# Six tiles of the scale section multiplied on TensorE, and odd activation tiles finished by VectorE

## The chip, the cores and the metric

The kernel runs on one Trainium2 chip, as one program on 8 cores. The cores exchange nothing: each computes its own part of the output and reads its own stream of weights. The time is the device time of the slowest core, in microseconds (us). Four engines compute on each core: TensorE (PE in the profile; its weight loads are PEld), VectorE (DVE), ScalarE (ACT) and GpSimd (POOL). SyncE (SP) issues the transfers of the weight stream.

## The reference, cut to what matters

The input is x (512 tokens by 2048 columns, fp32) and a conditioning vector c (2048). The layer first makes six vectors of 2048 numbers from c:

```
mod = jnp.dot(jax.nn.silu(c), w_ada) + b_ada          # (2048) @ (2048 x 12288)
shift1, scale1, gate1, shift2, scale2, gate2 = split(mod, 6)
h = rms_norm(x, norm1_w) * (1.0 + scale1) + shift1
proj = jnp.dot(h, w_in)
```

After that come two branches on proj (a gated DeltaNet and a windowed attention), their merge and output projection, and an MLP on a second normalised activation. All of them need h, so all of them wait for shift1 and scale1. A matrix of 2048 x 2048 fp32 is needed for each of the two vectors: 16 tiles of 128 rows by 2048 columns, 1 MB each.

## The kernel before, in words

**The stream.** SP (L396 and on) issues one ordered list of 1 MB tiles, `PLAN`. Its first 32 entries are tiles 0 to 31 of w_ada ("ada" tiles): 0 to 15 are the shift section, 16 to 31 the scale section. Then come two weight tiles, W0 and W1, then W2 and W3 and three ada tiles of the next section, and so on. The tiles land in a ring of four buffers, `raw`; entry n uses the buffer of entry n-4. So before SP issues entry n it waits until entry n-4 has been read: for an ada tile by the counter `ada_step`, which VectorE raises, and for a weight tile by `lo_done`. SP works through the list in order, so an entry that waits holds back all those behind it.

**Shift and scale.** Each ada tile holds 128 rows of w_ada. VectorE multiplies it by its 128 values of silu(c), one a partition, and adds it to `ada_acc` (128 x 2048): L908 for the first tile of a section, L911 for the other 15. When a section is through, TensorE sums over the partitions (`ada_sum`, L1385): 16 times, a 128 x 128 part of `ada_acc` is the stationary operand and one column of ones the moving one, and the result is one column of PSUM bank 7. The trace shows each of these fp32 matmuls as two, so 32 a section. VectorE adds the bias (L950) and, for the scale, makes `gain` = (1 + scale) * norm weight (L969). Between the tiles of the scale section VectorE also multiplies the 16 tiles of x by 1/rms (L962).

**The activation.** ScalarE then walks over the 16 tiles k of x: `scaled` = x * gain + shift (L552, fp32), and `act_hi` = `scaled` rounded to fp32r (L554). VectorE makes `act_lo` = `scaled` - `act_hi` (L974). TensorE uses both: every product is made of three matmuls, hi*hi, hi*lo and lo*hi (L1354 to L1356). A weight tile is split in the same way, in two pieces: ScalarE makes `w_hi` (L525) and VectorE `w_lo` (L933). There are four buffers of pieces, so piece q waits for TensorE to have used piece q-4 (`piece_used`). ScalarE splits W2 after k = 11 and W3 after k = 15; VectorE splits W1 ahead of k = 3 and W2 ahead of k = 12.

**The first projection** (TensorE, the loop over W0 to W3) needs, for tile k, nine matmuls of 512 columns: three for each of three groups of tokens. W4 to W7 follow with twelve matmuls each, and then a product with a small matrix, whose load GpSimd issues once all `act_hi` and `act_lo` are made.

Of the kernel before, what the change touches and what calls it, by code (L numbers as in the profile page):

```python
# [10 lines left out]
ACT = mybir.ActivationFunctionType  # L11
ALU = mybir.AluOpType
# [5 lines left out]
KT = D // P  # L18
# [30 lines left out]
PIECE = SLOT // 2  # L49
ADA_SECTIONS = 6  # L50
N_ADA = (ADA_SECTIONS - 1) * KT + KT // HALVES
W_SWKV, W_SWQ = 0, 4
W_DN = W_SWQ + 8
W_Z = W_DN + 3 * HEADS
# [56 lines left out]
C_COL, BADA, N1W, N2W, CONVW = 0, 16, 104, 120, 136  # L111
# [5 lines left out]
SH1, SC1, GA1, SH2, SC2, GA2 = (KT * n for n in range(6))  # L117
# [5 lines left out]
def hybrid_block_kernel(nc, wstream, mostream, adastream, adalast, wsmall, xT, params, unit_le, unit_masks, own_keep, att_mask, rope, ident_in, outT):  # L123
# [19 lines left out]
    raw = [r(f"raw{b}", [P, SLOT]) for b in range(4)]  # L143
# [4 lines left out]
    ada_acc = [r(f"ada_acc{b}", [P, SLOT]) for b in range(2)]  # L148
    par = r("par", [P, N_PAR])
    ones = r("ones", [P, P])  # L150
    ident = r("ident", [P, P])
    le = r("le", [P, UNITS, P])
    csilu = r("csilu", [P, KT])
    mod = r("mod", [P, 6 * KT])
    gain = r("gain", [P, 2, KT])
# [6 lines left out]
    act_hi = r("act_hi", [P, KT, TOKENS], FP32R)  # L162
# [7 lines left out]
    xs = r("xs", [P, KT, TOKENS])  # L170
    rstd = r("rstd", [P, TOKENS])
    scaled = [r(f"scaled{b}", [P, TOKENS]) for b in range(4)]
# [105 lines left out]
    bank = [ctx.enter_context(nc.psum_tensor(f"bank{n}", [P, 512], FP32)) for n in range(8)]  # L278
    dn_d = nc.dram_tensor("dn_d", [3 * HEADS, P, SEQ], FP32)

    def sem(name):
        return ctx.enter_context(nc.semaphore(name))

    def sems(name, n):
# [3 lines left out]
    raw_full = sems("raw_full", 8)  # L288
    par_in, x_in, le_in, sp_in, att_in, head_in, dm_in, xown_in, out_stored = (
        sem(n) for n in ("par_in", "x_in", "le_in", "sp_in", "att_in", "head_in", "dm_in", "xown_in", "out_stored"))  # L290
    conv_stored = sems("conv_stored", 2)

    hi_done, lo_done, piece_used, ada_step, ada_summed, mod_done = (sem(n) for n in ("hi_done", "lo_done", "piece_used", "ada_step", "ada_summed", "mod_done"))

    c_silu, ones_set, sq_done, sq_used, ln_done, rstd_done, x_scaled, gain_done, scaled_done, hi_made, lo_made = (
        sem(n) for n in ("c_silu", "ones_set", "sq_done", "sq_used", "ln_done", "rstd_done", "x_scaled", "gain_done", "scaled_done", "hi_made", "lo_made"))

# [33 lines left out]
    POS_ADA = {i: n for n, (kind, i) in enumerate(PLAN) if kind == "ada"}  # L331
# [17 lines left out]
    def buffer(pos):  # L349

        return BUFFER[pos]

    def landed(pos):

        return LANDED[pos]

    def part(t, c):
        return t[:, c * P:(c + 1) * P]

# [37 lines left out]
    @block.sync  # L397
    def _(sp):
        sp.dma_start(par[:, :], params).then_inc(par_in, 16)
        for n, (kind, i) in enumerate(PLAN):  # L400

            if n == EARLY:
                sp.wait_ge(ada_summed, ADA_SECTIONS - 1)
            elif n == EARLY + 1:
                sp.wait_ge(n_made, 3 * PAIRS)
                sp.wait_ge(v_turned, 2 * PAIRS)
            elif n == WIDE:
                sp.wait_ge(ada_summed, ADA_SECTIONS)
            elif n == WIDE + 1:
                sp.wait_ge(o_lo, PAIRS)  # L410
            if REUSES[n] is not None:
                before, j = PLAN[REUSES[n]]
                if before == "w":
                    sp.wait_ge(lo_done, 2 * j + 2)
                else:
                    sp.wait_ge(ada_step, j + 1)
            if kind == "w":
                src = w_source(i)
            elif i < 5 * KT:
                src = adastream[i]  # L420
            else:
                src = adalast[i - 5 * KT]
            sp.dma_start(raw[buffer(n)][:, :], src).then_inc(raw_full[buffer(n)], 16)

        for b in range(2):
            sp.wait_ge(out_done, b + 1)
            n = KT // HALVES // 2
            sp.dma_start(outT[b * n * P:(b + 1) * n * P, :].rearrange("(a p) n -> p a n", p=P), out_t[:, b * n:(b + 1) * n, :]).then_inc(out_stored, 16)
        sp.wait_ge(out_stored, 32)
# [84 lines left out]
    def _(act):  # L514
# [34 lines left out]
        for k in range(KT):  # L549
            if k >= 4:  # L550
                act.wait_ge(lo_made, k - 3)
            act.activation(scaled[k % 4][:, :], xs[:, k, :], ACT.Identity, bias=mod[:, SH1 + k:SH1 + k + 1], scale=gain[:, 0, k:k + 1]).then_inc(scaled_done, 1)  # L552
            act.wait_ge(scaled_done, k + 1)
            act.activation(act_hi[:, k, :], scaled[k % 4][:, :], ACT.Copy).then_inc(hi_made, 1)  # L554
            if k == 11:
                split_hi(2)

# [339 lines left out]
    def _(dve):  # L897
        cursor = [0]

        def ada(i):  # L900

            pos, section, m = POS_ADA[i], min(i // KT, 5), i % KT
            dve.wait_ge(raw_full[buffer(pos)], landed(pos))
            acc, src = ada_acc[section % 2], raw[buffer(pos)]
            if m == 0 and section >= 2:
                dve.wait_ge(ada_summed, section - 1)
            if m == 0:
                dve.tensor_scalar(acc[:, :], src[:, :], csilu[:, 0:1], None, ALU.mult).then_inc(ada_step, 1)  # L908
            else:
                dve.wait_ge(ada_step, i)  # L910
                dve.scalar_tensor_tensor(out=acc[:, :], in0=src[:, :], scalar=csilu[:, m:m + 1], in1=acc[:, :], op0=ALU.mult, op1=ALU.add).then_inc(ada_step, 1)  # L911

        def ada_half(i, t):

            pos, section, m = POS_ADA[i], min(i // KT, 5), i % KT
            acc, src = ada_acc[section % 2], raw[buffer(pos)]
            dve.wait_ge(raw_full[buffer(pos)], landed(pos))
            col = csilu[:, 2 * m + t:2 * m + t + 1] if section == 5 else csilu[:, m:m + 1]
            cols = slice(t * DH, (t + 1) * DH)
            if m == 0:  # L920
                dve.wait_ge(ada_summed, section - 1)
                last = dve.tensor_scalar(acc[:, cols], src[:, cols], col, None, ALU.mult)
            else:
                dve.wait_ge(ada_step, i)
                last = dve.scalar_tensor_tensor(out=acc[:, cols], in0=src[:, cols], scalar=col, in1=acc[:, cols], op0=ALU.mult, op1=ALU.add)
            if t:
                last.then_inc(ada_step, 1)
# [7 lines left out]
        def stream_to(w):  # L935

            while cursor[0] <= POS_W[w]:
                kind, i = PLAN[cursor[0]]
                if kind == "ada":
                    ada(i)  # L940
                else:
                    split_lo_piece(2 * i)
                    split_lo_piece(2 * i + 1)
                cursor[0] += 1

        def ada_finish(section):
            n = KT if section < 5 else KT // HALVES
            at = slice(KT * section, KT * section + n)
            dve.wait_ge(ada_summed, section + 1)
            dve.tensor_tensor(mod[:, at], bank[7][:, at], par[:, BADA + KT * section:BADA + KT * section + n], ALU.add).then_inc(mod_done, 1)  # L950

        dve.wait_ge(par_in, 16)
        dve.wait_ge(c_silu, 1)
        for i in range(2 * KT):
            ada(i)
            if i == KT:
                dve.wait_ge(rstd_done, 1)
                ada_finish(0)
            if i >= KT:

                k = i - KT
                dve.tensor_tensor(xs[:, k, :], xs[:, k, :], rstd[:, :], ALU.mult).then_inc(x_scaled, 1)  # L962
# [7 lines left out]
        for k in range(KT):  # L970
            if k in (3, 12):
                stream_to(1 + k // 12)
            dve.wait_ge(hi_made, k + 1)
            dve.tensor_tensor(act_lo[:, k, :], scaled[k % 4][:, :], act_hi[:, k, :].bitcast(FP32), ALU.subtract).then_inc(lo_made, 1)  # L974

# [31 lines left out]
        for i, (x, cs) in enumerate(((x1, cos), (x2, sin), (x2, cos), (x1, sin))):  # L1007
            n = qk(dve.tensor_tensor(rot[:, i, :, :], x, cs, ALU.mult))
# [281 lines left out]
        for n in range(4):  # L1290
            stream_to(W_OUT + 4 * n + (5 if n < 3 else 4))
            dve.wait_ge(wo_turned, n + 1)
            for j in range(4):
                k = 4 * n + j
# [56 lines left out]
    def _(pe):  # L1351
# [23 lines left out]

        def ada_sum(section):
            n = KT if section < 5 else KT // HALVES
            pe.wait_ge(ada_step, KT * (section + 1) if section < 5 else N_ADA)
            if section:

                pe.wait_ge(mod_done, section)
            acc = ada_acc[section % 2]
            for j in range(n):
                at = bank[7][:, KT * section + j:KT * section + j + 1]
                last = pe.matmul(at, part(acc, j), ones[:, 0:1], start=True, stop=section < 5)  # L1385
                if section == 5:
                    last = pe.matmul(at, acc[:, DH + j * P:DH + (j + 1) * P], ones[:, 0:1], start=False, stop=True)
            last.then_inc(ada_summed, 1)
# [10 lines left out]
                last = pe.matmul(bank[n][:, 0:PAIR_TOKENS], ones[:, :], sq[k % 2][:, n * PAIR_TOKENS:(n + 1) * PAIR_TOKENS], start=k == 0, stop=k == KT - 1)  # L1399
            last.then_inc(sq_used, 1)  # L1400
        ada_sum(0)
        ada_sum(1)


        for j in range(4):
# [608 lines left out]
```

## Time and profile before

| | |
|---|---|
| median of 3 runs | 1268.02 us (1265.75 to 1271.26) |
| profiled execution | 1270.48 us, span of its slowest core (core 2) 1268.6 us |
| spans of the 8 cores | 1254.5 to 1268.6 us |
| busy, core 2 | PE 1101.6, PEld 952.4, DVE 969.6, ACT 711.2, POOL 168.2 us |
| DMA | 325.43 MB, mean 257 GB/s |

The span runs from a core's first to its last instruction; the device time of the same execution is 1.9 us longer. Busy times are those of single engines beside each other and don't add up to the span. All times in the rows below are microseconds from the start of the span, unless they are marked ns.

### The profile page before, as it was taken

The numbers are of one execution on the slowest core, as the hardware profiler recorded it, in microseconds if no ns is written. First come the engines' busy times: TensorE is split into PE (matmuls) and PEld (weight loads), VectorE is DVE, ScalarE is ACT, GpSimd is POOL, SyncE is SP. The second block draws the span as 40 slices with busy tenths as digits, with TensorE's granted clock in tenths as the row PEclk, the third lists the DMA queues.
The fourth block names the chain that finished last, engine by engine and source line by source line (L and its number), as shares of the span: only waits on it lengthen the run. The fifth ranks groups of instructions, "written<-read, shape, count | busy, mean of one in ns | idle before, by whom it ended". The sixth has DMA issues, their size and how long they took to land.

```text
span 1268.6 us, 16432 instructions; the slowest of 8 cores (1254.5 to 1268.6 us)
## 1 busy us (share of the span) xinstructions
PE 1101.6 (87%) x6486; PEld 952.4 (75%) x6486; DVE 969.6 (76%) x1151; ACT 711.2 (56%) x1035; POOL 168.2 (13%) x191
## 2 busy tenths in 40 slices
PE   0330899999999999898898998989997999999998
PEld 0230678999999997797787987968775777777776
DVE  2579675889868865686787677868978889888886
ACT  0220754454444447656556566557757777777675
POOL 0000000023211112350431512500000000000000
PEclk9965799799989998899999999999998999999999
DMA  9999587599768858546355362579997899999995
GB/s 271 319 313 324 192 273 247 194 277 299 256 214 281 273 193 251 188 155 226 122 208 196 134 232 100 179 253 297 342 340 272 287 335 345 327 340 341 327 340 198
DMA packets 48316, 325.43 MB, mean 257 GB/s; under 512 B 5648, under 2 KB 6672, under 8 KB 10864
## 3 DMA queue, kind: packets, MB, share of 16 engines
q1 hardware_dynamic: 43248, 307.11, 72.4%
q0 software_dynamic: 4992, 17.27, 4.5%
q8 instruction: 51, 0.84, 0.3%
q14 instruction: 25, 0.20, 0.1%
HBM read 319.12 MB, written 5.24 MB: 256 GB/s over the span
## 4 chain that ended last, share of the span: by engine, by line
PE 57%; DMA 18%; DVE 16%; ACT 7%; issue 3%; SPq 0%; DVEq 0%; ACTq 0%; POOLq 0%
PE bank L1354 14%; PE bank L1356 14%; PE bank L1355 13%; DMA raw<-in_wstream_dram 7%; DMA raw<-in_adastream_dram 7%; DVE w_lo L933 6%; PE bank L1630 3%; PE bank L1636 3%; ACT w_hi L525 3%; DMA raw<-in_mostream_dram 3%; DVE ada_acc L911 3%; PE bank L1385 2%; PE bank L1614 2%; ACT scaled L552 1%; DMA raw_acc<-in_wstream_dram 1%
## 5 line engine op out<-in xcount | busy, mean ns | idle before, releaser
L933 DVE TENSOR_TENSOR w_lo<-raw,w_hi 128x1024 fp32r<-128x1024 f32 x276 | 330.9, 1231 | 88.5 <-ACT w_hi L525 85.8
L525 ACT ACTIVATE w_hi<-raw 128x1024 fp32r<-128x1024 f32 x276 | 283.6, 1056 | 131.6 <-DMA raw<-in_wstream_dram 91.0
L1354 PE MATMUL bank<-w_hi,h_hi 128*128 128x512 f32 x416 | 182.3, 438 | 14.7 <-DVE w_lo L933 10.9
L1354 PE MATMUL bank<-act_hi,w_hi 128*128 128x264 f32 (+1 forms) x640 | 189.0, 295 | 2.2 <-DVE w_lo L933 2.2
L1356 PE MATMUL bank<-act_lo,w_hi 128*128 128x264 f32 (+1 forms) x640 | 185.6, 290 | 0.0
L1355 PE MATMUL bank<-act_hi,w_lo 128*128 128x264 f32 (+1 forms) x640 | 185.3, 289 | 0.0
L911 DVE SCALAR_TENSOR_TENSOR ada_acc<-raw,csilu,ada_acc 128x2048 f32<-128x2048 f32 x63 | 148.0, 2349 | 34.5 <-DMA raw<-in_adastream_dram 33.1
L1355 PE MATMUL bank<-w_hi,h_lo 128*128 128x512 f32 x416 | 169.2, 407 | 0.0
L1356 PE MATMUL bank<-w_lo,h_hi 128*128 128x512 f32 x416 | 169.1, 407 | 0.0
L1354 PEld LDWEIGHTS bank<-act_hi,w_hi 128*128 128x128 f32 x640 | 126.2, 197 | 3.6 <-issue 2.8
L1355 PEld LDWEIGHTS bank<-act_hi,w_lo 128*128 128x128 f32 x640 | 126.4, 197 | 1.1 <-issue 0.3
L1356 PEld LDWEIGHTS bank<-act_lo,w_hi 128*128 128x128 f32 x640 | 125.8, 197 | 0.0
L505 POOL TENSOR_TENSOR a_lvl<-amat,joins 128x384 f32<-128x384 f32 (+1 forms) x72 | 101.5, 1431 | 132.4 <-DVE Tm L1170 84.1
L1354 PEld LDWEIGHTS bank<-w_hi,h_hi 128*128 128x128 f32 x416 | 81.6, 196 | 40.5 <-DVE w_lo L933 17.4
L1356 PEld LDWEIGHTS bank<-w_lo,h_hi 128*128 128x128 f32 x416 | 81.2, 195 | 19.9
L1355 PEld LDWEIGHTS bank<-w_hi,h_lo 128*128 128x128 f32 x416 | 81.9, 197 | 14.0 <-issue 0.2
L933 DVE TENSOR_TENSOR w_lo<-raw_acc,w_hi 128x1024 fp32r<-128x1024 f32 x66 | 78.3, 1221 | 9.4 <-ACT w_hi L525 8.6
L933 DVE TENSOR_TENSOR w_lo<-raw_late,w_hi 128x1024 fp32r<-128x1024 f32 x66 | 78.5, 1221 | 8.1 <-ACT w_hi L525 7.2
L525 ACT ACTIVATE w_hi<-raw_late 128x1024 fp32r<-128x1024 f32 x66 | 68.1, 1056 | 19.4 <-PE bank L1356 14.0
L1385 PE MATMUL bank<-ones,ada_acc 128*128 128x1 f32 x176 | 30.1, 300 | 54.5 <-DVE ada_acc L911 54.5
L525 ACT ACTIVATE w_hi<-raw_acc 128x1024 fp32r<-128x1024 f32 x66 | 67.8, 1054 | 15.3 <-PE bank L1356 8.2
L1385 PEld LDWEIGHTS bank<-ones,ada_acc 128*128 128x128 f32 x176 | 29.7, 262 | 55.3 <-DVE ada_acc L911 55.0
(296 smaller groups left out, 1987.1 us busy)
## 6 DMA issues: line engine op xcount, KB each, us to landing
raw<-in_wstream_dram SPq DMA_DIRECT2D x123, 1024.0 KB, 9.8
raw<-in_adastream_dram SPq DMA_DIRECT2D x80, 1024.0 KB, 8.9
raw_acc<-in_wstream_dram SPq DMA_DIRECT2D x25, 1024.0 KB, 16.2
raw_late<-in_wstream_dram SPq DMA_DIRECT2D x24, 1024.0 KB, 16.8
raw<-in_mostream_dram SPq DMA_DIRECT2D x15, 1024.0 KB, 14.8
raw_late<-in_mostream_dram SPq DMA_DIRECT2D x9, 1024.0 KB, 18.3
raw<-in_adalast_dram SPq DMA_DIRECT2D x8, 1024.0 KB, 5.9
raw_acc<-in_mostream_dram SPq DMA_DIRECT2D x8, 1024.0 KB, 16.2
```

Source lines behind the costliest of these rows:

```text
L505: pool.tensor_tensor(a_lvl[b][:, :, :], amat[b][:, :, :], joins[:, lvl, :].unsqueeze(1).to_broadcast([P, batch_n[b], P]), ALU.mult).then_i ...
L525: act.activation(w_hi[q % 4][:, :], raw[buffer(pos)][:, half * PIECE:(half + 1) * PIECE], ACT.Copy).then_inc(hi_done, 1)
L552: act.activation(scaled[k % 4][:, :], xs[:, k, :], ACT.Identity, bias=mod[:, SH1 + k:SH1 + k + 1], scale=gain[:, 0, k:k + 1]).then_inc(sca ...
L911: dve.scalar_tensor_tensor(out=acc[:, :], in0=src[:, :], scalar=csilu[:, m:m + 1], in1=acc[:, :], op0=ALU.mult, op1=ALU.add).then_inc(ada_ ...
L933: dve.tensor_tensor(w_lo[q % 4][:, :], raw[buffer(POS_W[w])][:, half * PIECE:(half + 1) * PIECE], w_hi[q % 4][:, :].bitcast(FP32), ALU.sub ...
L1354: pe.matmul(out, a_hi, b_hi, start=first, stop=False)
L1355: pe.matmul(out, a_lo, b_hi, start=False, stop=False)
L1356: return pe.matmul(out, a_hi, b_lo, start=False, stop=last)
L1385: last = pe.matmul(at, part(acc, j), ones[:, 0:1], start=True, stop=section < 5)
L1614: last = pe.transpose(part(bank[X_BANK[b]], i), Tm[b][:, i, :], ident[:, :])
L1630: last = pe.matmul(part(bank[Y_BANK[b]], i), a_lvl[b][:, i, :], Xm[b][:, i, :], start=True, stop=True)
L1636: last = pe.matmul(part(bank[Y_BANK[b]], i), Ym[b][:, i, :], Tm[b][:, i, :], start=True, stop=True)
```

## The change

Six of the 16 scale tiles, numbers 21, 23, 25, 27, 29 and 31, no longer go through VectorE. TensorE multiplies them itself: 16 times per tile, the 128 x 128 part of the tile in `raw` is the stationary operand and the column of silu(c) the moving one, accumulated in the same 16 columns of bank 7. A matmul of the identity with the bias starts the sum. The order on TensorE is: bias, tiles 21, 23, 25, 27, 29, then the 16 sums over `ada_acc` with the other ten tiles, then tile 31. SP now waits for `ada_direct` where it reuses the buffer of such a tile. VectorE still does the ten other tiles and all 16 products of L962; it copies the scale from bank 7 in place of adding the bias.

For odd k, ScalarE writes `act_hi` straight from x (one instruction in place of two), and VectorE makes `scaled` for itself ahead of the subtraction. For even k nothing changes.

```
+ADA_PE = (21, 23, 25, 27, 29, 31)
...
+    def steps(i):
+        return i + 1 - sum(n <= i for n in ADA_PE)
...
                 if before == "w":
                     sp.wait_ge(lo_done, 2 * j + 2)
+                elif j in ADA_PE:
+                    sp.wait_ge(ada_direct, ADA_PE.index(j) + 1)
                 else:
-                    sp.wait_ge(ada_step, j + 1)
+                    sp.wait_ge(ada_step, steps(j))
...
+            if k % 2:
+                act.activation(act_hi[:, k, :], xs[:, k, :], ACT.Identity, bias=mod[:, SH1 + k:SH1 + k + 1], scale=gain[:, 0, k:k + 1]).then_inc(hi_made, 1)
+            else:
+                act.activation(scaled[k % 4][:, :], xs[:, k, :], ACT.Identity, bias=mod[:, SH1 + k:SH1 + k + 1], scale=gain[:, 0, k:k + 1]).then_inc(scaled_done, 1)
+                act.wait_ge(scaled_done, k // 2 + 1)
+                act.activation(act_hi[:, k, :], scaled[k % 4][:, :], ACT.Copy).then_inc(hi_made, 1)
...
         for i in range(2 * KT):
-            ada(i)
+            if i not in ADA_PE:
+                ada(i)
...
+            if k == 1:
+                dve.wait_ge(gain_done, 1)
+            if k % 2:
+                dve.tensor_scalar(scaled[k % 4][:, :], xs[:, k, :], gain[:, 0, k:k + 1], mod[:, SH1 + k:SH1 + k + 1], ALU.mult, ALU.add).then_inc(odd_scaled, 1)
+                dve.wait_ge(odd_scaled, k // 2 + 1)
...
         ada_sum(0)
-        ada_sum(1)
+        pe.wait_ge(mod_done, 1)
...
+        scales = [bank[7][:, SC1 + j:SC1 + j + 1] for j in range(KT)]
+        pe.matmul(bank[7][:, SC1:SC1 + KT], ident[:, :], par[:, BADA + SC1:BADA + SC1 + KT], start=True, stop=False)
+        def direct(i):
+            pos = POS_ADA[i]
+            pe.wait_ge(raw_full[buffer(pos)], landed(pos))
+            for j in range(KT):
+                last = pe.matmul(scales[j], part(raw[buffer(pos)], j), csilu[:, i - KT:i - KT + 1], start=False, stop=i == ADA_PE[-1] and j == KT - 1)
+            last.then_inc(ada_direct, 1)
+            return last
+        for i in ADA_PE[:-1]:
+            direct(i)
+        pe.wait_ge(ada_step, steps(2 * KT - 1))
+        for j in range(KT):
+            pe.matmul(scales[j], part(ada_acc[1], j), ones[:, 0:1], start=False, stop=False)
+        direct(ADA_PE[-1])
```

The other edits renumber counters (`ada_summed`, `ada_step`), since section 1 no longer raises `ada_summed` and six steps are missing.

## Rows read from the trace of the kernel before

**Rows 1.** The list of cores: span, mean granted TensorE clock.

```profile
core 2: 1268.6 us, clock 0.940
```

**Rows 2.** VectorE's timeline, core 2: start, us, instruction, idle before it and releaser.

```profile
79.67 1.29 DVE L908 TENSOR_SCALAR ada_acc<-raw,csilu 128x2048 f32<-128x2048 f32 x1 [1.62 <-DMA raw<-in_adastream_dram]
...
96.80 0.70 DVE L962 TENSOR_TENSOR xs<-xs,rstd 128x528 f32<-128x528 f32 x1
97.41 2.35 DVE L911 SCALAR_TENSOR_TENSOR ada_acc<-raw,csilu,ada_acc 128x2048 f32<-128x2048 f32 x1
...
127.73 2.35 DVE L911 SCALAR_TENSOR_TENSOR ada_acc<-raw,csilu,ada_acc 128x2048 f32<-128x2048 f32 x1
```

**Rows 3.** The windows view, DVE alone: stretch, busy, clock, DMA share, GB/s.

```profile
95.00:127.70 32.70, 31.75 (x22) 0.50 1.00 325
```

**Rows 4.** TensorE's timeline, core 2, from the first sums to the first projection.

```profile
78.10 6.98 PE L1385 MATMUL bank<-ones,ada_acc 128*128 128x1 f32 x32 [9.47 <-DVE ada_acc L911]
130.13 6.99 PE L1385 MATMUL bank<-ones,ada_acc 128*128 128x1 f32 x32 [45.05 <-DVE ada_acc L911]
139.87 0.79 PE L1354 MATMUL bank<-w_hi,act_hi 128*128 128x512 f32 x1 [2.75 <-DVE act_lo L974]
140.46 0.63 PE L1355 MATMUL bank<-w_hi,act_lo 128*128 128x512 f32 x1
140.89 0.63 PE L1356 MATMUL bank<-w_lo,act_hi 128*128 128x512 f32 x1
```

**Rows 5.** Weight loads of line 1385, 78 to 86 us: duration min/median/max in ns, first and last start.

```profile
L1385 PEld LDWEIGHTS bank<-ones,ada_acc x32: 287/333/334, 78.1 to 84.7; 128*128 128x128 f32 x32
```

**Rows 6.** The windows view, PE alone, core 2: stretch, busy, clock, DMA share, GB/s.

```profile
78.10:85.10 7.00, 6.98 (x32) 0.50 1.01 325
...
853.00:854.00 1.00, 1.00 (x11) 1.00 0.00 0
855.00:856.00 1.00, 1.00 (x6) 0.50 0.00 0
```

**Rows 7.** TensorE's timeline: the sums of the next section, begun at full clock.

```profile
338.42 3.63 PE L1385 MATMUL bank<-ones,ada_acc 128*128 128x1 f32 x32
```

**Rows 8.** DMA issues at 88.3, 144.9 and 111.5 us: last, the us to landing.

```profile
raw<-in_adastream_dram SPq DMA_DIRECT2D x1, 1024.0 KB, 6.8
raw<-in_adastream_dram SPq DMA_DIRECT2D x1, 1024.0 KB, 5.8
raw<-in_adastream_dram SPq DMA_DIRECT2D x1, 1024.0 KB, 9.8
```

**Rows 9.** ScalarE's timeline, core 2: the first activation tile and the next.

```profile
137.58 0.83 ACT L552 ACTIVATE scaled<-xs,mod,gain 128x528 f32<-128x528 f32 x1 [1.65 <-DVE gain L969]
...
138.98 0.81 ACT L552 ACTIVATE scaled<-xs,mod,gain 128x528 f32<-128x528 f32 x1
```

**Rows 10.** TensorE's timeline, core 2: from W3 to W4, and from W5 to W6.

```profile
175.24 0.39 PE L1355 MATMUL bank<-w_hi,act_lo 128*128 128x512 f32 x1
175.47 0.40 PE L1356 MATMUL bank<-w_lo,act_hi 128*128 128x512 f32 x1
175.91 0.50 PE L1354 MATMUL bank<-w_hi,act_hi 128*128 128x512 f32 x1
...
181.69 0.40 PE L1356 MATMUL bank<-w_lo,act_hi 128*128 128x512 f32 x1
182.88 0.50 PE L1354 MATMUL bank<-w_hi,act_hi 128*128 128x512 f32 x1 [0.78 <-DVE w_lo L933]
```

**Rows 11.** VectorE's timeline, core 2, after the activation.

```profile
161.96 0.71 DVE L974 TENSOR_TENSOR act_lo<-scaled,act_hi 128x528 fp32r<-128x528 f32 x1 [0.69 <-ACT act_hi L554]
...
174.63 2.36 DVE L933 TENSOR_TENSOR w_lo<-raw,w_hi 128x1024 fp32r<-128x1024 f32 x2 [0.85 <-ACT w_hi L525]
...
203.09 2.56 DVE L933 TENSOR_TENSOR w_lo<-raw,w_hi 128x1024 fp32r<-128x1024 f32 x2 [9.24 <-ACT w_hi L525]
```

**Rows 12.** ScalarE's timeline, core 2, at 202 us.

```profile
202.00 1.06 ACT L525 ACTIVATE w_hi<-raw 128x1024 fp32r<-128x1024 f32 x1 [0.81 <-PE bank L1356]
```

More of the change, by code:

```diff
@@ L291, in hybrid_block_kernel @@
     conv_stored = sems("conv_stored", 2)
-    hi_done, lo_done, piece_used, ada_step, ada_summed, mod_done = (sem(n) for n in ("hi_done", "lo_done", "piece_used", "ada_step", "ada_summed", "mod_done"))
+    hi_done, lo_done, piece_used, ada_step, ada_direct, ada_summed, mod_done = (sem(n) for n in ("hi_done", "lo_done", "piece_used", "ada_step", "ada_direct", "ada_summed", "mod_done"))
+    odd_scaled = sem("odd_scaled")
     c_silu, ones_set, sq_done, sq_used, ln_done, rstd_done, x_scaled, gain_done, scaled_done, hi_made, lo_made = (
@@ L402, in _ @@
             if n == EARLY:
-                sp.wait_ge(ada_summed, ADA_SECTIONS - 1)
+                sp.wait_ge(ada_summed, ADA_SECTIONS - 2)
             elif n == EARLY + 1:
@@ L407, in _ @@
             elif n == WIDE:
-                sp.wait_ge(ada_summed, ADA_SECTIONS)
+                sp.wait_ge(ada_summed, ADA_SECTIONS - 1)
             elif n == WIDE + 1:
@@ L551, in _ @@
                 act.wait_ge(lo_made, k - 3)
-            act.activation(scaled[k % 4][:, :], xs[:, k, :], ACT.Identity, bias=mod[:, SH1 + k:SH1 + k + 1], scale=gain[:, 0, k:k + 1]).then_inc(scaled_done, 1)
-            act.wait_ge(scaled_done, k + 1)
-            act.activation(act_hi[:, k, :], scaled[k % 4][:, :], ACT.Copy).then_inc(hi_made, 1)
+            if k % 2:
[4 more added lines that the diff above has]
+                act.activation(act_hi[:, k, :], scaled[k % 4][:, :], ACT.Copy).then_inc(hi_made, 1)
             if k == 11:
@@ L904, in ada @@
             acc, src = ada_acc[section % 2], raw[buffer(pos)]
-            if m == 0 and section >= 2:
-                dve.wait_ge(ada_summed, section - 1)
+            if m == 0 and section == 3:
+                dve.wait_ge(ada_direct, len(ADA_PE))
+            elif m == 0 and section >= 2:
+                dve.wait_ge(ada_summed, max(section - 2, 1))
             if m == 0:
@@ L909, in ada @@
             else:
-                dve.wait_ge(ada_step, i)
+                dve.wait_ge(ada_step, steps(i - 1))
                 dve.scalar_tensor_tensor(out=acc[:, :], in0=src[:, :], scalar=csilu[:, m:m + 1], in1=acc[:, :], op0=ALU.mult, op1=ALU.add).then_inc(ada_step, 1)
@@ L920, in ada_half @@
             if m == 0:
-                dve.wait_ge(ada_summed, section - 1)
+                dve.wait_ge(ada_summed, section - 2)
                 last = dve.tensor_scalar(acc[:, cols], src[:, cols], col, None, ALU.mult)
             else:
-                dve.wait_ge(ada_step, i)
+                dve.wait_ge(ada_step, steps(i - 1))
                 last = dve.scalar_tensor_tensor(out=acc[:, cols], in0=src[:, cols], scalar=col, in1=acc[:, cols], op0=ALU.mult, op1=ALU.add)
@@ L948, in ada_finish @@
             at = slice(KT * section, KT * section + n)
-            dve.wait_ge(ada_summed, section + 1)
+            if section == 1:
+                dve.wait_ge(ada_direct, len(ADA_PE))
+                dve.tensor_copy(mod[:, at], bank[7][:, at]).then_inc(mod_done, 1)
+                return
+            dve.wait_ge(ada_summed, max(section, 1))
             dve.tensor_tensor(mod[:, at], bank[7][:, at], par[:, BADA + KT * section:BADA + KT * section + n], ALU.add).then_inc(mod_done, 1)
@@ L1377, in ada_sum @@
             n = KT if section < 5 else KT // HALVES
-            pe.wait_ge(ada_step, KT * (section + 1) if section < 5 else N_ADA)
+            pe.wait_ge(ada_step, steps(KT * (section + 1) - 1 if section < 5 else N_ADA - 1))
             if section:
@@ L1401, in _ @@
         ada_sum(0)
-        ada_sum(1)
+        pe.wait_ge(mod_done, 1)
+        pe.wait_ge(c_silu, 1)
+        pe.wait_ge(le_in, 32)
+        pe.wait_ge(par_in, 16)
+        scales = [bank[7][:, SC1 + j:SC1 + j + 1] for j in range(KT)]
[13 more added lines that the diff above has]
+        direct(ADA_PE[-1])
         for j in range(4):
```

## The prediction

> **What bounds the kernel now.** I read the list of cores first [rows 1]: core 2 is the slowest, and all working is on its trace. Its execution took 1270.48 us with a span of 1268.6, so 1.9 us lie around the span. That execution is 2.5 us above the median of the runs shown, 1268.0; the sum is a difference within that execution, and I add it to the median.
>
> Next I read VectorE's timeline up to the end of the scale section. There the reader is to see two rhythms: a tile at 2.35 us, followed by a product of x at 0.70 [rows 2]. Together they step 2.88 us. From 97.41 (tile 21) to 127.73 (tile 31) are ten tiles in 30.3 us, 3.03 a tile, so VectorE's own step isn't all of it; in this stretch it is busy for 31.75 of 32.70 us, and the DMA share is 1.00 at 325 GB/s [rows 3]. A 1 MB tile at that rate is 3.2 us. So the two limits lie almost on each other, and what the change takes from VectorE can't bring the last tile forward by more than a few tenths: the queue is full. Only the tail behind the last tile is free of it: 2.35 us on VectorE, then 6.99 us of TensorE sums, ending at 137.12 [rows 2, 4]. The activation starts at 137.58 [rows 9].
>
> Last I read TensorE's timeline: idle for 45.05 us before those sums [rows 4]. This is the idle time that the change fills.
>
> **TensorE's new work.** A direct tile has the same matmuls as a sum: 16 times, a 128 x 128 fp32 stationary part and one moving column, shown as 32. The 32 weight loads start from 78.1 to 84.7, so the step is 6.6 / 31 = 0.213 us and a tile costs 32 x 0.213 = 6.81 us. They ran at a granted clock of 0.50 (1.2 GHz) [rows 5, 6]. The clock stands at 0.50 through the 7 us of sums, although TensorE is busy all the time; and sums that begin at the full clock lose it on the way: 1.00 in 853 to 854, 0.50 in 855 to 856 [rows 6]. One-column matmuls neither raise the clock nor hold it, so I price all seven groups (six tiles and the 16 sums) at 6.81: 47.7 us, and 0.2 for the last one's end, 47.9. The bias matmul runs before tile 21 lands, in idle time. TensorE's 45.05 idle us don't cover this, because it can't begin before tile 21.
>
> The Trainium skill, "TensorE: Matmul & The Clock Gate", section "Why this matters for your kernels", says that continuous work takes TensorE to its full clock and that idle gaps lose it. By that rule the 48 us stream would run at the full clock, at half this price; the rows above speak against it for one-column matmuls. Its result is a rival below.
>
> **When it starts and ends.** Tile 21 is issued at 88.3 and takes 6.8 us [rows 8]: 95.1. Nothing before it changes. From there TensorE is late by itself: two tiles of stream take about 6.1 us, one direct tile 6.81. Ends of tiles 21, 23, 25, 27, 29: 101.9, 108.7, 115.6, 122.4, 129.2. Then the sums, whose ten tiles VectorE has long finished (tile 29, issued at 115.6, lands by 122.4 and tile 30 some 3.2 behind it), 136.0; then tile 31, at 143.0 with its end. Before, this point was 137.12: **5.9 us later.** Behind it nothing changes: a copy for the addition, 0.17 us in either form by the nearest small ones, I cost at nothing (0.1 either way).
>
> **SP's queue.** It waits for tile 21 before it issues 25, for 23 before 27, and so on, and what stands behind (26, 28, 30, W0, and so on) waits too. Tile 25 can be issued at 101.9 and lands at 108.7 at the earliest by the 6.8 us of a transfer with two others ahead, at 107.7 by the 5.8 us of a lone one [rows 8]. TensorE is ready for it at 108.7. The same holds for 27, 29 and 31. So the transfer hides, with at most 1 us to spare and at worst none; with a full queue the row shows 9.8 us [rows 8]. I take no stall; bounds: 0 to 3.0 us for each of two round trips (21 to 25 to 29), that is 0 to 6.0.
>
> **VectorE and ScalarE in the activation.** ScalarE's step for a tile is 138.98 - 137.58 = 1.40 us [rows 9]. For odd k it falls to about 0.73 (the 0.81 us instruction less its overlap): 8 x 0.67 = 5.4 us saved. VectorE gains 8 scalings of 128x528. No row has this form; above it stands the 0.70 us product of the same size, below it 0.33, the 1.29 us TENSOR_SCALAR of 128x2048 by size [rows 2]. I take 0.4, 3.2 us in all (bounds 2.6 to 5.6); it sits in the 0.69 us idle that VectorE has before each `act_lo` [rows 11]. What does it bring? Nine matmuls of 512 columns a tile, stepping 0.233 at full clock (175.24 to 175.47 [rows 10]), need 2.1 us a tile on TensorE, more than ScalarE's 1.40. TensorE is the bound of this stage, and the saving is off the path. It lets the weight stream restart earlier than it otherwise would.
>
> **What is given back.** Before, TensorE waited at the first projections for `w_lo`: from the last matmul of W3 at 175.47 to the next is 0.44 for a step of 0.23, and before W6 181.69 to 182.88 is 1.19, 0.96 too many [rows 10]. W5 and W7 are like W4. In sum 3 x 0.21 + 0.96 = 1.6 us. Afterwards the supply is less late than TensorE: the activation starts 5.9 late and ends 0.5 late (161.96 [rows 11] + 5.9 - 5.4); W3's second piece then waits until TensorE has used the last of W1, after 72 matmuls: 145.8 + 12 x 0.43 + 60 x 0.233 = 164.9, and is split by 164.9 + 1.06 + 1.2 = 167.2, against 161.96 + 0.71 + 2.36 = 165.0 at the earliest now. That is 2.2 later, so W4 is split from 176.8 instead of 174.63 [rows 11, 12], while TensorE reaches it at 175.70 + 5.9 = 181.6. The waits go: -1.6 (bounds -1.6 to 0). At 202 us ScalarE waits for TensorE and VectorE for ScalarE, 9.24 us [rows 11, 12]: every chain hangs on TensorE there, so what it is late by then is late at the end.
>
> Sum: 5.9 + 0 - 1.6 = +4.3 us in this execution, 1268.0 + 4.3 = **1272.3 us**.
>
> **The rivals.**
> *A: the stream falls behind (21%).* If a transfer issued at the end of a direct tile takes not 6.8 but 8.3 us, halfway to the full queue's 9.8, each round trip loses 1.5 us and two lose 3: 4.3 + 3 = +7.3, 1275.3. For it: the share of 1.00 [rows 3]. Against: the buffers released late leave the queue emptier.
> *B: the clock rises (8%).* This is the other side. At full clock 32 of these matmuls take 3.63 us, some 3.5 in a row [rows 7]. Then tile 30 is the last that VectorE adds, done near 127.0 as now (127.73 less the 0.70 product between [rows 2]), the sums end at 130.5 and tile 31 at 134.0: -3.1. The first projection starts at full clock: twelve matmuls now step 0.43 [rows 4] and then 0.23, -2.3. The supply is ahead too: -1.6. Sum -7.0: 1261.0. It decides from where a tile costs 6.0 us: then 95.1 + 7 x 6.0 is the end of now. By the skill's rule above the time would be this one; against it stand three stretches of rows.
> *C: ScalarE was the bound after all (12%).* If the first projection follows the supply, the end is late only by what the activation is late, 0.5, and W3's 2 us: about +2, 1270. For it: the four waits [rows 10]. Against: they are 1.6 us together.
> *D: the change moves nothing (4%)*, because the phase of later slow stretches of the clock hides it: 1268.
>
> **How the numbers follow.** The likeliest has 55%, its own range 1269.3 to 1275.3. The range for 8 in 10 leaves out B and the far end of A: 1265 to 1278. From no change this measurement tells about 0.5%, 6.3 us: faster is below 1261.7, slower above 1274.3. Slower: A's greater part (0.16) and a quarter of the likeliest (0.14). Faster: B's greater part and a little for what I don't see (0.08). The rest is within 0.5%: 0.62.
>
> **What would show it.** On TensorE's row between 95 and 143 us: one stretch of one-column matmuls without idle time over 0.3 us, 6.8 a tile, clock 0.50. Gaps between tiles with a DMA as releaser show A; a clock of 1.00 and 3.5 a tile show B. ScalarE's first `scaled` starts at 143.5, the last `act_lo` ends near 163, and the wait before W6 is gone. If that wait is still there and larger, C holds. I would be wrong above all in the 6.81 us a tile: 0.1 us more or less moves the end by 0.7.

## The result, and the profile after

The changed kernel takes 1270.93 us (median of 20 runs) against 1267.6 us for the kernel before (20 runs). The ratio is 1.0028, with a 95% interval of 1.0019 to 1.0037: 3.5 us slower, between 2.4 and 4.7. The forecast was 4.3. Measured again on another chip (run e8 below) the ratio was 1.0047 (1.0026 to 1.0068). Five of the 20 runs before and four of the 20 after fell in a slower state of the chip (1300 to 1362 us) and are left out of the ratios.

The page of the changed kernel, busy times and chain, from its slowest core:

```profile
PE 1134.9 (89%) x6680; PEld 985.4 (78%) x6680; DVE 957.9 (75%) x1153; ACT 706.2 (56%) x1027; POOL 170.9 (13%) x191
...
PE 62%; DMA 16%; DVE 14%; ACT 5%; issue 2%; SPq 0%; DVEq 0%; ACTq 0%
```

TensorE is 33 us busier than in the page before (1101.6; 34 us on the same core 2, at 1135.8), VectorE 12 us less. In the list of cores another core is now the slowest, so stages are compared on core 2 or as means of all eight:

```profile
core 2: 1267.9 us, clock 0.942
...
core 4: 1269.7 us, clock 0.942
```

TensorE's timeline on core 2, the answer to [rows 4] (columns: start, us, instruction, idle before it and releaser):

```profile
93.56 13.97 PE L1438 MATMUL bank<-csilu,raw 128*128 128x1 f32 x64 [9.73 <-DMA raw<-in_adastream_dram]
107.99 6.99 PE L1438 MATMUL bank<-csilu,raw 128*128 128x1 f32 x32 [0.46 <-DMA raw<-in_adastream_dram]
116.58 13.81 PE L1438 MATMUL bank<-csilu,raw 128*128 128x1 f32 x64 [1.60 <-DMA raw<-in_adastream_dram]
130.26 6.97 PE L1446 MATMUL bank<-ones,ada_acc 128*128 128x1 f32 x32
137.09 6.97 PE L1438 MATMUL bank<-csilu,raw 128*128 128x1 f32 x32
146.80 0.80 PE L1377 MATMUL bank<-w_hi,act_hi 128*128 128x512 f32 x1 [2.75 <-DVE act_lo L997]
```

Here the reader sees the whole cost, 6.9 us on this core. Two tiles (x64) take 13.8 us and one group 6.83 (130.26 to 137.09), back to back, with two waits for the stream. The section ends at 137.09 + 6.97 = 144.06, where it ended at 137.12, and the first projection starts at 146.80 instead of 139.87. The windows view of that stretch (busy, granted clock, DMA share, GB/s):

```profile
93.50:143.70 50.20, 48.08 (x223) 0.50 0.82 258
```

Of these 50 us TensorE is busy for 48, and the clock stands at 0.50 (1.2 GHz) all through. The DMA share is 0.82 where it was 0.96 in the same stretch before; from 95.0 to 127.7 us, the stretch of [rows 3], it is 0.89 where it was 1.00. The stream now waits for TensorE. The three issues that hang on tiles 21, 23 and 25 (core 2, at 100.6, 107.6 and 115.0 us; the last figure is us to landing), the answer to [rows 8]:

```profile
raw<-in_adastream_dram SPq DMA_DIRECT2D x1, 1024.0 KB, 7.4
raw<-in_adastream_dram SPq DMA_DIRECT2D x1, 1024.0 KB, 9.0
raw<-in_adastream_dram SPq DMA_DIRECT2D x1, 1024.0 KB, 8.1
```

They take 7.4, 9.0 and 8.1 us, not 6.8, and the first two make the waits of 0.46 and 1.60. Over the eight cores the waits behind tile 21 add up to 0.4 to 2.3 us, 1.3 in the mean. In the second measurement of the same kernel (e8) they add up to 0.7 to 4.7 us, 2.3 in the mean.

The activation on core 4 (ScalarE, then VectorE), the answer to [rows 9, 11]:

```profile
142.41 0.83 ACT L563 ACTIVATE scaled<-xs,mod,gain 128x528 f32<-128x528 f32 x1 [6.91 <-DVE gain L987]
143.27 0.64 ACT L565 ACTIVATE act_hi<-scaled 128x528 fp32r<-128x528 f32 x1
143.81 0.81 ACT L561 ACTIVATE act_hi<-xs,mod,gain 128x528 fp32r<-128x528 f32 x1
144.53 0.81 ACT L563 ACTIVATE scaled<-xs,mod,gain 128x528 f32<-128x528 f32 x1
```

```profile
144.57 0.55 DVE L994 TENSOR_SCALAR scaled<-xs,gain,mod 128x528 f32<-128x528 f32 x1
145.15 0.71 DVE L997 TENSOR_TENSOR act_lo<-scaled,act_hi 128x528 fp32r<-128x528 f32 x1
...
146.68 2.35 DVE L946 TENSOR_TENSOR w_lo<-raw,w_hi 128x1024 fp32r<-128x1024 f32 x2
148.95 0.55 DVE L994 TENSOR_SCALAR scaled<-xs,gain,mod 128x528 f32<-128x528 f32 x1
149.54 1.32 DVE L997 TENSOR_TENSOR act_lo<-scaled,act_hi 128x528 fp32r<-128x528 f32 x2
```

An odd tile costs ScalarE 0.72 us (143.81 to 144.53). The new scaling costs VectorE 0.55. After its split of W1 (146.68, 2.35 us) VectorE has no idle time left: it, not ScalarE, now ends this stage.

Where TensorE waits for VectorE between 165 and 245 us, first before and then after, core 2 (us in total, times, longest):

```profile
PE bank L1354 <- DVE w_lo L933: 3.0, 2, 2.2
```

```profile
PE bank L1377 <- DVE w_lo L946: 0.3, 1, 0.3
```

The wait before W6 [rows 10] is gone; on none of the eight cores is TensorE idle for over 0.15 us between 165 and 200 us. A table of stages, each the mean over the eight cores of the profiled execution, in us from the start of the span:

| end or start of | before | after | later by |
|---|---|---|---|
| first `act_lo` (the projection starts) | 139.0 | 145.5 | 6.5 |
| last `act_lo` | 161.9 | 164.4 | 2.5 |
| last matmul of W3 on TensorE | 174.6 | 181.0 | 6.4 |
| ScalarE reads the first projection (L567) | 177.9 | 182.6 | 4.7 |
| TensorE starts the small product behind W7 | 187.6 | 192.4 | 4.7 |
| ScalarE squares the q and k tokens (L582) | 217.9 | 221.3 | 3.4 |

Behind that the cores go apart: in single cores the difference at the end of the profiled executions runs from -4 to +15 us. On the core with +15 (core 4) the mean granted clock is 0.942, and 0.949 before. The end of one execution tells nothing of 4 us; the ratio over 20 runs does.

### The profile page after: what moved, and what is told of

It is laid out like the page before. It is cut to its first block, busy times and chain, and to the rows that moved or that the text cites. A ratio compares the mean times of both kernels' runs of the same rounds, so it can differ in the third digit from the quotient of the medians.

```text
span 1269.7 us, 16817 instructions; the slowest of 8 cores (1251.2 to 1269.7 us)
## 1 busy us (share of the span) xinstructions
PE 1134.9 (89%) x6680; PEld 985.4 (78%) x6680; DVE 957.9 (75%) x1153; ACT 706.2 (56%) x1027; POOL 170.9 (13%) x191
## 4 chain that ended last, share of the span: by engine, by line
PE 62%; DMA 16%; DVE 14%; ACT 5%; issue 2%; SPq 0%; DVEq 0%; ACTq 0%
PE bank L1377 15%; PE bank L1378 14%; PE bank L1379 14%; DMA raw<-in_adastream_dram 7%; DVE w_lo L946 6%; DMA raw<-in_wstream_dram 6%; PE bank L1675 4%; PE bank L1681 3%; DMA raw<-in_mostream_dram 3%; ACT w_hi L533 3%; PE bank L1438 2%; PE bank L1659 2%; DVE ada_acc L924 1%; PE bank L1408 1%; DVE amat L1176 1%
## 5 line engine op out<-in xcount | busy, mean ns | idle before, releaser
L924 DVE SCALAR_TENSOR_TENSOR ada_acc<-raw,csilu,ada_acc 128x2048 f32<-128x2048 f32 x57 | 133.9, 2348 | 45.3 <-DMA raw<-in_adastream_dram 44.0
L1378 PEld LDWEIGHTS bank<-w_hi,h_lo 128*128 128x128 f32 x416 | 81.2, 195 | 13.8 <-issue 0.2
L938 DVE SCALAR_TENSOR_TENSOR ada_acc<-raw,csilu,ada_acc 128x1024 f32<-128x1024 f32 x38 | 62.5, 1685 | 0.9 <-DMA raw<-in_adalast_dram 0.9
L1675 PE MATMUL bank<-Xm,a_lvl 128*128 128x128 f32 x480 | 62.8, 279 | 0.0
```

The lines of the kernel that those rows point to most:

```text
L1378: pe.matmul(out, a_lo, b_hi, start=False, stop=False)
L1675: last = pe.matmul(part(bank[Y_BANK[b]], i), a_lvl[b][:, i, :], Xm[b][:, i, :], start=True, stop=True)
```

## The experiments

Beside the ratio (slowest core, 95% interval) a second figure is given: the difference in the mean span of the eight cores, over the runs that the ratio counts, against the kernel before on the same chip, with one standard error of the kernel's own mean in brackets (that of the kernel before is 0.2 to 0.4). It is the steadier one for a shift that all cores share. Starts of the projection and other stages are again means over the eight cores of a profiled execution, set against e12 (the kernel before: projection at 136.8, last `act_lo` 159.7, first read of the projection 175.6). On the chips of the experiments the projection starts about 2 us earlier than on the one above, so stages are not compared with it. Among the experiments they are: e12 ran on the chip of e9 to e11, while e1 to e4 and e5 to e8 ran on two others, where the kernel before was not profiled.

**e1: the direct tiles alone.** The activation is as before:

```
-            if k % 2:
-                act.activation(act_hi[:, k, :], xs[:, k, :], ACT.Identity, ...)
-            else:
...
-            if k % 2:
-                dve.tensor_scalar(scaled[k % 4][:, :], xs[:, k, :], ...)
```

> The six direct tiles alone; the activation is as before. Theory (TensorE's late start is what costs, and what is given back comes from the odd tiles' saving on ScalarE, which lets the weight stream restart less late): the first projection starts 6 to 7 us later on every core, as in the changed kernel, the last act_lo ends as much later, the waits of TensorE before W4 to W7 stay, and nothing is given back: +6.5 us, ratio 1.005. Rival (the later stages have slack that swallows part of any late start, whatever the activation does): as the changed kernel, +3.5 us, 1.0028.

Measured: ratio 1.0051 (1.0033 to 1.0070), mean of the cores +8.1 us (1.1). Without the longest of its four executions, the profiled one at 1277.8 us, the mean is +7.4 (1.2). The projection starts at 144.5, 7.7 later; the last `act_lo` ends as much later, the first read of the projection is 8.9 later, and the waits before W4 to W7 are still there, on the slowest core:

```profile
PE bank L1369 <- DVE w_lo L943: 2.0, 2, 1.5
```

Nothing is given back, as the theory had it.

**e2: the odd tiles alone**, the opposite cut.

> The odd activation tiles alone; all 16 scale tiles go through VectorE as before. Theory: the first projection starts as before (138.5 to 139.9 us), the last act_lo ends some 4 us earlier, the waits of TensorE before W4 to W7 (1.6 us) go and the wait near 239 us gets shorter: -2 to -3 us, ratio 0.998. Rival (ScalarE is off the path, as the nine matmuls a tile take 2.1 us against its 1.4): 0, ratio 1.000.

Measured: ratio 0.9988 (0.9967 to 1.0009), mean of the cores -0.9 us (0.7). Without the longest of its 11 executions (1274.1 us) the mean is -1.5 (0.4). The last `act_lo` ends 4.3 us earlier (155.4), TensorE's waits between 165 and 200 us are gone on all eight cores, and the projection is read 1.7 earlier (174.0). So the stage moved as the theory says, by less than it says at the end, and the interval of the ratio holds no change as well: the sign of the whole is not shown by this run alone.

**e3 and e4: the sums made twice and three times**, a late start with nothing else changed:

```
+        pe.wait_ge(ada_step, 2 * KT)
+        pe.wait_ge(mod_done, 1)
+        for _ in range(1):        # e4: range(2)
+            for j in range(KT):
+                pe.matmul(bank[7][:, SC1 + j:SC1 + j + 1], part(ada_acc[1], j), ones[:, 0:1], start=True, stop=True)
         ada_sum(1)
```

> The kernel before, in which TensorE makes the 16 sums of the scale section twice. It delays the start of the activation by one group of one-column matmuls at the end of the section, 6.8 us at a clock of 0.50, and touches nothing else. Theory: all later work moves with it, +6.8 us, ratio 1.0054. Rival (slack downstream): +3.5 to +4, 1.003. If one-column matmuls kept up long enough raised the clock, the second group would take 3.5 us and all would be +3.5.

> The same with the 16 sums made three times, 20.5 us of one-column matmuls in a row. Theory: +13.6 us, ratio 1.0107, and the clock stays at 0.50 through all of it. Rival (a fixed slack of some 3 us downstream): +10.5, 1.008. Rival (the clock rises in a long enough stream): under +8.

Measured: e3 1.0029 (1.0016 to 1.0041), mean of the cores +5.2 (0.7), start 6.4 later. e4 1.0084 (1.0070 to 1.0098), mean +12.2 (0.5), start 13.2 later. TensorE's timeline of e4 and its clock there:

```profile
127.52 13.81 PE L1406 MATMUL bank<-ones,ada_acc 128*128 128x1 f32 x64 [45.29 <-DVE ada_acc L911]
141.19 6.96 PE L1385 MATMUL bank<-ones,ada_acc 128*128 128x1 f32 x32
```

```profile
128.00:148.00 20.00, 20.00 (x95) 0.50 0.55 182
```

Three groups cost 3 x 6.83 at 0.50; this longer stream doesn't raise the clock. Of both late starts some 1 us is missing at the end by the mean of the cores, and 2.5 to 3 by the ratio. From the first group to the second the ratio grows by 0.0055, 6.9 us: the full price. So the theory's "all moves with it" holds for the second group, and the rival's small fixed slack for the first. By the mean of the cores that slack, 1.2 us, is under two standard errors. Where it lies these runs don't show: at the read of the projection e3 is still 6.5 and e4 13.2 late, at the squares of the q and k tokens 5.9 and 13.0.

**e5 to e7 and the changed kernel again, on one chip.** e5 puts five dense matmuls ahead of the sums of the kernel before:

```
+        pe.wait_ge(ada_step, 2 * KT - 3)
+        for _ in range(5):
+            pe.matmul(bank[3][:, :], ones[:, :], par[:, 0:512], start=True, stop=True)
         ada_sum(1)
```

> The kernel before, with five dense fp32 matmuls of 128x512 into an unused bank on TensorE, begun when VectorE has done tile 28 (near 121 us) and so done ahead of tile 31. It tests the price of the one-column matmuls: the theory says that a group of 16 costs 6.8 us because the clock stands at 0.50, not because of the operation. Then the sums behind the dense ones run at a clock of 1.00 in 3.5 us instead of 7.0, the activation starts 3.4 us earlier: -3 to -4 us, ratio 0.997. Rival (the price is that of loading weights and does not follow the clock, or the dense ones are still running when tile 31 is added): 0 or up to +2.

Measured: 0.9979 (0.9970 to 0.9988), mean -2.5 (0.3). Its timeline, slowest core:

```profile
118.16 6.32 PE L1404 MATMUL bank<-par,ones 128*128 128x512 f32 x10 [35.83 <-DVE ada_acc L911]
127.30 5.87 PE L1385 MATMUL bank<-ones,ada_acc 128*128 128x1 f32 x32 [2.83 <-DVE ada_acc L911]
```

The sums take 5.87 instead of 6.99, and 4.7 to 6.3 us over the cores: the dense ones end 2.2 to 3.1 us too early, and the clock falls to 0.50 during the sums (on this core 0.93 in 126 to 129 us, 0.50 in 129 to 132). So the sums save 1.3 us in the mean and not the 3.4 expected. The whole saved 2.6; where the other 1.3 come from isn't shown. The price follows the clock, as e10 and e11 show more clearly.

e6 adds two dense matmuls behind the sums, and the odd tiles' change.

> The same with two more dense matmuls behind the sums, in the 2.75 us in which TensorE waits for the first activation tile, and with the odd tiles' change. Theory: the clock is still 1.00 when the first projection starts, 12 matmuls step 0.23 instead of 0.43, -2.3 more, and the odd tiles bring -1: -6 to -7 us, ratio 0.995. Rival (the clock falls during the one-column sums, the two dense ones then take 3.5 us and hold up the projection): -3.

Measured: 0.9958 (0.9942 to 0.9974), mean -5.2 (0.5): 5.3 us, short of the 6 to 7. The sums took 4.0 to 5.7 us over the cores, part of them at 0.50. On seven of the eight cores the two dense ones ran so long, in part at the low clock, that they held up the projection; on core 3 they didn't:

```profile
126.43 4.03 PE L1394 MATMUL bank<-ones,ada_acc 128*128 128x1 f32 x32 [1.76 <-DVE ada_acc L915]
130.32 3.34 PE L1416 MATMUL bank<-par,ones 128*128 128x512 f32 x4
134.53 0.50 PE L1363 MATMUL bank<-w_hi,act_hi 128*128 128x512 f32 x1 [0.86 <-DVE act_lo L983]
```

e7 is the changed kernel with tile 31 given back to VectorE:

```
-ADA_PE = (21, 23, 25, 27, 29, 31)
+ADA_PE = (21, 23, 25, 27, 29)
...
-        direct(ADA_PE[-1])
+        last.then_inc(ada_direct, 1)
```

> The changed kernel with tile 31 given back to VectorE, so five direct tiles, and the 16 sums last. By the prediction's working TensorE is through with tile 29 at 129.2 us (129.7 with the stalls seen), and VectorE with tile 31 at about 131, so the sums end near 138, 1 to 2 us later than in the kernel before instead of 6.5: ratio of 0.999 to 1.001. Rival (it is not the last group's length behind the queue that costs, but the direct tiles as such): as the changed kernel, 1.003.

Measured: 0.9999 (0.9987 to 1.0010), mean -1.2 (0.5). On its slowest core TensorE waits again for VectorE ahead of the sums:

```profile
113.45 14.09 PE L1438 MATMUL bank<-csilu,raw 128*128 128x1 f32 x64 [1.13 <-DMA raw<-in_adastream_dram]
131.05 6.99 PE L1446 MATMUL bank<-ones,ada_acc 128*128 128x1 f32 x32 [3.52 <-DVE ada_acc L924]
```

With five direct tiles and the odd tiles' change together the time is that of the kernel before. The five aren't free: the projection starts at 139.1 us in the mean, some 2 us later than in e12 (another chip), about what the odd tiles give back. The sixth, behind the sums, costs the most: with it (e8, the same chip) the start is 144.5, 5.4 later.

e8 is the changed kernel itself.

> The changed kernel itself, on this chip beside the others, with the spans of all its cores against those of the kernel before. By the slowest core the ratio should be 1.0028 again. The mean over the eight cores should be +4.5 to +5: 6.5 at the start of the projection less 1.6 of waits that go.

Measured: 1.0047 (1.0026 to 1.0068), mean of the cores +5.1 (0.5). The expected 1.0028 lies within the interval, near its end.

**e9: half a tile's products.** The kernel leaves out every second product of a direct tile, so half of the scale's columns lack these six tiles.

```
-            for j in range(KT):
+            for j in range(0, KT, 2):
                 last = pe.matmul(scales[j], part(raw[buffer(pos)], j), csilu[:, i - KT:i - KT + 1], ...)
```

> The changed kernel in which a direct tile makes only 8 of its 16 products (columns 1, 3, 5 and so on of the scale lack the six tiles). All waits and all transfers stay. If TensorE's 6.8 us a tile is what sets the end of the section, a tile now takes 3.4 us, the stream no longer waits for TensorE, tile 30 is added near 127 us, the 16 sums end near 134 and tile 31 near 137.5: the start of the projection as in the kernel before instead of 6.5 us later, ratio of 0.998 to 1.000. Rival (the waits between SP, TensorE and the ring are what costs, whatever a tile takes): 1.003 or more.

Measured: 0.9971 (0.9959 to 0.9982), a little under the range given; mean -2.4 (0.3), start 0.2 earlier than before. TensorE's timeline, slowest core:

```profile
106.39 3.57 PE L1438 MATMUL bank<-csilu,raw 128*128 128x1 f32 x16 [3.22 <-DMA raw<-in_adastream_dram]
112.43 3.57 PE L1438 MATMUL bank<-csilu,raw 128*128 128x1 f32 x16 [2.46 <-DMA raw<-in_adastream_dram]
118.59 3.57 PE L1438 MATMUL bank<-csilu,raw 128*128 128x1 f32 x16 [2.59 <-DMA raw<-in_adastream_dram]
124.75 6.99 PE L1446 MATMUL bank<-ones,ada_acc 128*128 128x1 f32 x32 [2.59 <-DVE ada_acc L924]
131.59 3.55 PE L1438 MATMUL bank<-csilu,raw 128*128 128x1 f32 x16
```

All waits and transfers of the change are still there, but now TensorE idles 2.5 to 3.2 us before each of these groups but the last, and the late start is gone. So TensorE's time per tile is the cause, and the ring's new waits alone cost nothing. This doesn't clear them at the full time per tile: there each buffer comes free at least 3.4 us later, and the waits for the stream are the 1.3 us (2.3 in e8) of the start named above.

**e10 and e11: dense matmuls up to the sums.** e10 is e6 with eight of them ahead in place of five, so with the odd tiles' change and two dense ones behind; e11 has also nine ahead of the shift section's sums.

> The kernel before with the odd tiles' change, eight dense matmuls ahead of the scale sums and two behind. With five, the clock fell after the 2 to 3 us idle between the dense ones and the sums, and only part of the sums ran at 1.00. With eight, TensorE should be busy until tile 31 is added and the sums take 3.5 to 4 us on every core: 1 to 1.5 us less than with five, ratio 0.995. Rival (the dense ones run over the moment at which tile 31 is added): no gain over 0.9958.

> The same, with nine dense matmuls ahead of the sums of the shift section too. Those sums hold up VectorE by 4.2 us at 81 us, but the stream stays full then except for a dip near 90 us. If that dip costs, sums of 3.5 us give back up to 2 us: ratio 0.993 to 0.994. If the stream alone sets tile 31's landing, nothing: as the run without them.

Measured: e10 0.9945 (0.9934 to 0.9957), mean -5.8 (0.3); e11 0.9933 (0.9918 to 0.9948), mean -8.2 (0.4). In e10 the sums took 3.73 to 5.02 us over the cores, not 3.5 to 4 on every one. On core 4 they lose the clock on the way (0.50 in 129 to 132 us), though no idle time lies ahead of them:

```profile
116.80 9.48 PE L1413 MATMUL bank<-par,ones 128*128 128x512 f32 x16 [35.15 <-DVE ada_acc L915]
126.20 5.02 PE L1394 MATMUL bank<-ones,ada_acc 128*128 128x1 f32 x32
```

e11 on its slowest core:

```profile
66.28 7.89 PE L1411 MATMUL bank<-par,ones 128*128 128x512 f32 x18
74.45 3.73 PE L1394 MATMUL bank<-ones,ada_acc 128*128 128x1 f32 x32 [0.28 <-DVE ada_acc L915]
115.34 8.99 PE L1415 MATMUL bank<-par,ones 128*128 128x512 f32 x16 [37.16 <-DVE ada_acc L915]
124.22 3.73 PE L1394 MATMUL bank<-ones,ada_acc 128*128 128x1 f32 x32
```

```profile
74.40:78.20 3.80, 3.73 (x32) 0.99 0.98 351
...
124.20:128.00 3.80, 3.80 (x34) 1.00 1.03 351
128.00:133.00 5.00, 1.78 (x4) 0.98 0.98 321
133.00:136.00 3.00, 2.93 (x7) 0.50 0.67 251
```

On this core both groups of sums run at the full clock in 3.73 us, and the clock is lost again in the gap before the projection (0.50 from 133). On the others the first group took 4.5 to 7.0 us, with 0.8 to 2.7 us idle ahead of it, and the second 3.7 to 5.1. e11 is the fastest kernel of this study, 8.5 us under the kernel before by its ratio, the odd tiles' change included.

**e12: the kernel before**, profiled beside e9 to e11.

> The kernel before, profiled on this chip, to set the stages of the others against it: the first projection should start 6 to 7 us earlier than in the changed kernel, and the waits near 180 us should be there. Its time is that of the kernel before, ratio 1.000.

Its one time was 1262.03 us, beside a median of 1262.73 for the kernel before on that chip. Its projection starts at 136.8 us; e8, on a chip that gets its first tiles as early, starts at 144.5, which is 7.6 later and so a little over the 6 to 7 expected. In e12 TensorE waits between 165 and 200 us on seven of the eight cores.

## Why the prediction came out near, step by step

- **The price of a direct tile.** Forecast 6.81 us at a clock of 0.50, measured 6.83. e9 shows that it is the cause of the late start; e10 and e11 show, on the same matmuls in the sums, that the price follows the clock.
- **When it starts.** Tile 21 landed at 95.1 on core 2 in the execution before; it lands at 93.5 in the one after. Nothing before it had changed, so 1.6 us of the forecast rested on one execution's landing (94.1 and 93.1 in the mean of the cores).
- **No stall of the stream.** This step missed. Forecast 0, measured 0.4 to 2.3 us a core. The transfer has 7.4 to 9.0 us to landing on core 2, between the 6.8 that I took and the 9.8 of the full queue [rows 8]. It was rival A in small: on core 2 the start is 6.9 late, which is the 5.9 forecast, less 1.6 for the earlier landing, with 2.1 of stall and 0.5 more for the ends and steps of the groups.
- **The saving in the activation.** The term was mis-sized: 5.4 us forecast, 4.0 measured (6.5 late at the start, 2.5 at the last `act_lo`). ScalarE saved what was said, 0.68 a pair. But VectorE's scaling costs 0.55, not 0.4 (4.4 us in all, within the bounds of 2.6 to 5.6), and with its two splits of 2.35 us VectorE ends behind ScalarE. I had set the saving of ScalarE alone. TensorE was the bound of this stage, so the 1.4 us less cost nothing.
- **What is given back.** Forecast 1.6 at W4 to W7. Measured on TensorE itself it is 6.4 - 4.7 = 1.7, between the last matmul of W3 and the product behind W7, where the waits lay. By e1 and e2 it comes from the odd tiles: without them nothing comes back, with them alone the product behind W7 starts 1.6 earlier.
- **"What is late by 202 us is late at the end."** This missed too. From the read of the projection to the squares the lateness falls from 4.7 to 3.4: the 51st tile of the stream, which ScalarE waits for there, has 8.0 us to landing before and 6.7 after (means of the cores). In the other runs of the study that transfer takes 6.1 to 7.5, so part of this is the one execution before. e3 and e4 have some slack too, 1 us by the mean of the cores and 2.5 to 3 by the ratio. Where it lies stays open.
- **Rival B** fell: 50 us of one-column matmuls at 0.50 (with 2.1 us of waits in them), and 20 us without a wait in e4. The rule of the Trainium skill ("TensorE: Matmul & The Clock Gate", "Why this matters for your kernels"), that continuous work brings the full clock, doesn't hold for these; for the dense ones ahead of e11's second sums it does (0.79 from 115.3 to 124.2 us, 1.00 behind). **Rival C** fell with the table: the start of the projection, not the supply, sets the pace. **Rival D** falls with both ratios, whose intervals lie above 1.

The sum of 4.3 lies between the 3.5 and the 5.9 us of the two measurements. That it is so near is in part chance: the stalls and the ends of the groups add what the earlier landing and the slack behind the projection take away.

## What to carry to other kernels

Idle time of an engine is only worth what fits between the arrival of its input and the deadline: of 45 us of idle TensorE time only the 35 from the landing of tile 21 (95.1) to the sums (130.1) could be used, and they held five direct tiles, not six. Price small matmuls at the clock that the trace shows for their own kind. Where such a group stands on the path, dense matmuls in the idle time right ahead of it can be worth more than moving work onto it: here they made the kernel 2.6 to 8.5 us faster (e5 alone; e6, e10 and e11 with the odd tiles' change), and the change made it 3.5 to 5.9 slower.

## What the runs showed of the hardware

- One-column fp32 matmuls with a 128x128 stationary part cost 0.427 us each at a granted clock of 0.50 and 0.23 at 1.00 (a group of 16 takes 6.83 to 6.99 or 3.73 us), and leave the clock at 0.50 through 50.2 us with 48.1 of work (the changed kernel, core 2) and through 20 us of unbroken work (e4). Begun at 1.00, they can fall to 0.50 on the way, also with no idle time ahead of them (e10, core 4).
- Dense fp32 matmuls of 128x512 raised the clock from 0.50 to 1.00 in e5, e6, e10 and e11. With 1.8 to 3.1 us idle behind them part of the next sums ran at 0.50 (e5, e6), and once all of them did, behind 2.7 us (e11, core 7, 6.99 us).
- A 1 MB transfer took 7.4 to 9.0 us to landing with one other tile under way ahead of it and one issued 0.4 us behind, where 5.8 was the figure for a lone one and 9.8 that of a full queue [rows 8].
- VectorE's TENSOR_SCALAR with two vector operands took 0.55 us for 128x528, where one with a single operand took 1.29 us for 128x2048 [rows 2].
